# Three banks for the outputs of an attention, and the roots of the final norm on ScalarE

**Profiler page.** The page is one execution under the profiler, slowest core; times in us unless marked ns, Lnnn a source line. Parts: engine busy times, 40 slices in busy tenths (PEclk is TensorE's granted clock), DMA queues, the critical chain, the costliest instruction groups (busy, mean ns, idle before and its releaser), DMA issues.

```text
span 2826.6 us, 34708 instructions
## 1 busy us (share of the span) xinstructions
PE 2780.7 (98%) x13354; PEld 2268.8 (80%) x13354; DVE 1855.4 (66%) x2702; ACT 1537.7 (54%) x2658; POOL 185.5 (7%) x302
## 2 busy tenths in 40 slices
PE   8999999999999999999999999999999999999998
PEld 7887788888888888876888888788788788788786
DVE  6766776676567667666776776667754754746654
ACT  6547754654765465456654646665445444444443
POOL 1000100000000000015001001110100000000000
PEclk9999999999999999999999999999999999999999
DMA  8665466576546756661566675366655555655552
GB/s 261 232 213 185 142 218 245 188 235 210 185 141 211 252 186 229 218 204 47 189 222 228 216 260 190 118 211 224 239 204 189 202 190 191 209 192 170 195 186 90
DMA packets 358660, 559.40 MB, mean 198 GB/s; under 512 B 15680, under 2 KB 245056, under 8 KB 358240
## 3 DMA queue, kind: packets, MB, share of 16 engines
q1 hardware_dynamic: 350752, 535.02, 56.1%
q0 software_dynamic: 7600, 21.81, 2.3%
q10 hardware_dynamic: 144, 0.36, 0.0%
HBM read 556.03 MB, written 1.10 MB: 197 GB/s over the span
## 4 chain that ended last, share of the span: by engine, by line
PE 94%; DVE 3%; ACT 1%; issue 1%; POOL 0%; DMA 0%; SPq 0%; DVEq 0%; ACTq 0%; POOLq 0%
PE ps L698 39%; PE ps L788 27%; PE ps L704 20%; PE ps L668 4%; PE ps L869 1%; PE ps L900 1%; ACT SB L1576 1%; ACT JUNK L1432 0%; PE ps L757 0%; POOL ST L2455 0%; PE ps L910 0%; PE ps L877 0%; DVE XL L1884 0%; PE ps L845 0%; DMA RAW<-in_ffn_w_in 0%
## 5 line engine op out<-in xcount | busy, mean ns | idle before, releaser
L698 PE MATMUL ps<-HI,XH 128*128 128x512 f32 x2480 | 983.2, 396 | 3.0 <-DVE LO L1848 2.3
L698 PE MATMUL ps<-LO,XH 128*128 128x512 f32 x2480 | 968.0, 390 | 0.0
L1843 DVE TENSOR_TENSOR LO<-RAW,HI 128x1024 fp32r<-128x1024 f32 x468 | 569.0, 1224 | 341.6 <-ACT HI L1412 338.1
L704 PE MATMUL ps<-HI,XL 128*128 128x512 f32 x2480 | 767.5, 391 | 0.4
L1412 ACT ACTIVATE HI<-RAW 128x1024 fp32r<-128x1024 f32 x468 | 492.8, 1059 | 468.6 <-PE ps L788 314.1
L1848 DVE SCALAR_TENSOR_TENSOR LO<-RAW,GC,HI 128x512 fp32r<-128x512 f32 (+1 forms) x896 | 623.6, 746 | 188.8 <-ACT HI L1419 186.4
L1419 ACT ACTIVATE HI<-RAW,GC 128x512 fp32r<-128x512 f32 (+1 forms) x896 | 587.8, 714 | 153.7 <-PE ps L704 129.3
L704 PEld LDWEIGHTS ps<-HI,XL 128*128 128x128 f32 x2480 | 463.6, 188 | 107.9 <-DVE XL L1884 9.8
L698 PEld LDWEIGHTS ps<-HI,XH 128*128 128x128 f32 x2480 | 466.0, 188 | 100.5 <-DVE LO L1848 3.6
L698 PEld LDWEIGHTS ps<-LO,XH 128*128 128x128 f32 x2480 | 466.2, 188 | 92.0
L788 PE MATMUL ps<-HI,AH 128*128 128x512 f32 x856 | 266.3, 392 | 0.0
(11 more groups left out here) (217 smaller groups left out, 2058.4 us busy)
## 6 DMA issues: line engine op xcount, KB each, us to landing
RAW<-in_ffn_w_in SPq DMA_DIRECT2D x350, 512.0 KB, 4.6
RAW<-in_ffn_w_out SPq DMA_DIRECT2D x88, 1024.0 KB, 4.9
RAW<-in_w_ada SPq DMA_DIRECT2D x48, 1024.0 KB, 5.0
RAW<-in_w_in SPq DMA_DIRECT2D x44, 1024.0 KB, 5.0
RAW<-in_w_ffn_in SPq DMA_DIRECT2D x88, 512.0 KB, 4.6
RAW<-in_diff_w_in SPq DMA_DIRECT2D x24, 1024.0 KB, 5.0
RAW<-in_w_ffn_out SPq DMA_DIRECT2D x22, 1024.0 KB, 4.9
RAW<-in_moba_w_in SPq DMA_DIRECT2D x12, 1024.0 KB, 5.1
```

The costliest lines, as they stand in the source:

```text
L698: e.matmul(ps[:, b + t, 0:nw], XH[:, k, t * P:(t + 1) * P], q[s][:, c * nw:(c + 1) * nw], start=(k == 0 and q is HI), stop=False)
L704: i = e.matmul(ps[:, b + t, 0:nw], XL[:, k, t * P:(t + 1) * P], HI[s][:, c * nw:(c + 1) * nw], start=False, stop=(k == 7))
L1843: e.tensor_tensor(LO[n % NSPLIT][:, 0:w], RAW[t.buf][:, at[1] * w:(at[1] + 1) * w], HI[n % NSPLIT][:, 0:w].bitcast(F32), ALU.subtract).the ...
```

**Starting point.**

| what | before |
|---|---|
| median of three runs | 2828.41 us |
| profiled execution, its own time | 2828.45 us |
| its span | 2826.6 us |
| TensorE matmul busy | 2780.7 us (98%) |
| VectorE busy | 1855.4 us (66%) |
| ScalarE busy | 1537.7 us (54%) |
| GpSimd busy | 185.5 us (7%) |
| granted TensorE clock | 0.999 |

**Computes.**

```python
def rmsnorm(x, w):
    y = xf * lax.rsqrt(jnp.mean(xf * xf, axis=-1, keepdims=True) + EPS)
    return (y * w.astype(jnp.float32)).astype(x.dtype)

def diff_attention(...):          # 8 heads of 2 x 64, values of 128
    ...
        sc = jnp.einsum('bqhcd,bkhcd->bhcqk', qc, kc) * scale
        p = masked_probs(sc, pos[None, :] <= qpos[:, None])
        a = p[:, :, 0] - lam_full * p[:, :, 1]
        return jnp.einsum('bhqk,bkhe->bqhe', a.astype(v.dtype), v)
    o = rms_norm(o, subln_g, DIFF_SUBLN_EPS) * (1.0 - lambda_init)
    return o.reshape(B, S, H * DIFF_V_DIM) @ w_out

def second_block(...):
    for l in range(DEPTH_2):
        h = modulate(rmsnorm(x, norm1[l]), sh1, sc1)
        ...
        h2 = modulate(rmsnorm(x, norm2[l]), sh2, sc2)
        ...
    return rmsnorm(x, final_norm)
```

**Modification.** The outputs of a pair of the differential attention go to banks 6, 7 and 5 by turns, so TensorE waits for pair i - 3; the first product into bank 5 by the output projection waits for pair 5. In `modulated`, VectorE forms the mean square between the two halves of the weighting, not behind both, and ScalarE no longer splits one weight tile before the sums of squares of the first rows. For the final norm alone, VectorE takes a reciprocal of the mean square and ScalarE a square root of that; GpSimd drops out. ScalarE does one square root of a constant ahead of it.

```diff
+        s_rv = sem("s_rv")
...
+        def diff_bank(i):
+            return (6, 7, 5)[i % 3]
...
# TensorE
             def rows_of_outputs(st, w, hook, end0):
                 def ready(k, t):
+                    if (k, t) == (0, 0) and st.kind == "diff":
+                        e.wait_ge(s_o, st.c["o"] + 12)
...
                 def mixed(i):
                     e.wait_ge(s_pt, c["pt"] + i + 1)
-                    if i >= 2:
-                        e.wait_ge(s_o, c["o"] + (2 * (i - 1) if diff else i - 1))
-                    outputs(st, i, st.t["PT"], i % 2, 6 + i % 2, nj, P if diff else 64, value(i))
+                    if diff and i >= 3:
+                        e.wait_ge(s_o, c["o"] + 2 * (i - 2))
+                    elif not diff and i >= 2:
+                        e.wait_ge(s_o, c["o"] + i - 1)
+                    outputs(st, i, st.t["PT"], i % 2, diff_bank(i) if diff else 6 + i % 2, nj, P if diff else 64, value(i))
...
# ScalarE, modulated
-                split(w + 3)
+                if b.k == NK:
+                    e.wait_ge(s_const, 2)
+                    e.activation(stats_of(b.k, 1)[7], ONE[:, :], ACT.Sqrt)
                 row_squares(b, 0)
                 split(w + 4)
                 if b.k == NK:
-                    row_squares(b, 1)
+                    for t in range(2):
+                        if t == 1:
+                            row_squares(b, 1)
+                        r2 = stats_of(b.k, t)[7]
+                        e.wait_ge(s_rv, t + 1)
+                        e.activation(r2, r2, ACT.Sqrt).then_inc(s_pw, 1)
                     return
...
# VectorE, modulated
                     for h in range(2):
+                        if h == 1:
+                            e.wait_ge(s_sq, b.h_sq[t])
+                            e.tensor_scalar(v2, n0, n1, 1e-6, ALU.add, ALU.add).then_inc(s_pv, 1)
                         e.wait_ge(s_h, n["h"] + 2 * t + h + 1)
...
                         e.tensor_tensor(part(M[:, t, :], h), part(H[:, t, :], h), part(G[b.g.buf], h), ALU.mult
                                         ).then_inc(s_u, 1)
-                    e.wait_ge(s_sq, b.h_sq[t])
-                    e.tensor_scalar(v2, n0, n1, 1e-6, ALU.add, ALU.add).then_inc(s_pv, 1)
+                    if k == NK:
+                        e.wait_ge(s_pv, n["pv"] + t + 1)
+                        e.reciprocal(r2, v2).then_inc(s_rv, 1)
                     if t == 0:
                         split(w + 3)
                     e.wait_ge(s_pw, b.h_pw[t])
...
# GpSimd
-            modulated(bounds[NK])
```

More of the change, by code:

```diff
@@ L1621, in sums @@
                     for t in range(2):
-                        square(ps[:, 6 + i % 2, t * P:(t + 1) * P], ST[:, 32 + 6 * i + t:33 + 6 * i + t],
+                        square(ps[:, diff_bank(i), t * P:(t + 1) * P], ST[:, 32 + 6 * i + t:33 + 6 * i + t],
                                st.t["RC"][:, i, t, 0:1], s_eq)
@@ L2139, in in_place @@
                     for t in range(2):
-                        e.scalar_tensor_tensor(out=M[:, t, i * P:(i + 1) * P], in0=ps[:, 6 + i % 2, t * P:(t + 1) * P],
+                        e.scalar_tensor_tensor(out=M[:, t, i * P:(i + 1) * P], in0=ps[:, diff_bank(i), t * P:(t + 1) * P],
                                                scalar=r[:, t:t + 1], in1=SGN[:, :], op0=ALU.mult, op1=ALU.mult
```

**Estimate beforehand.** TensorE was taken to bound the program, the change acting where it waits: 1.8 us from two attentions, 0.8 us from four boundaries, nothing at the end, 2.6 us less in all, giving 2825.8 us, 8 in 10 between 2823.4 and 2828.0.

**Outcome.** About level: a run takes 0.4% less time than it did.

The changed kernel takes 2817.30 us (median of five runs, 2816.80 to 2818.45) against 2828.56 us of the kernel before beside it (2828.08 to 2829.05): 11.26 us less. The ratio is 0.996, with a 95% interval of 0.9947 to 0.9972. The profiled execution took 2817.14 us, its span is 2815.1 us, and the granted TensorE clock is 0.999 as before.

A forecast was written before the change was run, and what follows sets the result against it.

The forecast's parts named there:

- 1.8 us in two differential attentions: Two differential attentions: the last pair's product runs earlier and the projection waits for pair 5 itself, 0.9 us saved in each.
- 0.8 us at four boundaries between steps: Four modulated boundaries: the earlier mean square, set against ScalarE's later split of a tile, saves 0.2 us at each.
- even, 0.1 us either way: End of the program: mean square between the halves, then reciprocal and square root on another engine, costs as much as before.
- the move of the mean square between the halves of the weighting: Modulated boundaries: the mean square moves ahead of half of 1.28 us of weighting, so GpSimd's root overlaps that half.
- ScalarE's later split of a weight tile: Modulated boundaries: ScalarE splits a tile later, counted against the gain within the 0.2 us given to each boundary.
- the prediction's sign: Modulated boundaries: ScalarE splitting a tile later was counted as a cost, with no size of its own.
- The fear of the late split: Modulated boundaries, strongest way to the other side: ScalarE's late split holds up VectorE by about half a us at each.
- The step: Differential attentions: pair to pair the chain runs through ScalarE alone, 12.9 us of back-to-back work that keeps its length.
- the 0.91 us taken for the product: Differential attentions: length of the last pair's product, which started only after pair 5 was brought out; basis of 0.9 us each.
- The prediction's strongest case for a loss: Boundaries and tail: late split and table changes from square roots, 3 us lost against 1.8 us, 2829.6 us; no separate chance.

**Why the prediction was wrong.**

The prediction was 2825.8 us with a range of 2823.4 to 2828.0 us, and a chance of 0.06 for a gain above 0.2%; the time is 2817.30 us, 11.26 us or 0.40% below the kernel before. The direction was right, the size was not: 2.6 us were forecast, 1.8 us in two differential attentions, 0.8 us at four boundaries between steps, and nothing at the end. Read from the starts of the matmuls and from the end of the span, the two traces give 1.4 us, 4.6 us and 5.6 us.

**The main cause was missed: the end of GpSimd's list.** The prediction took the end of the program as a chain of operations behind the last product, in which one root replaces another, "even, 0.1 us either way". That chain did come out even, 11.05 us against 11.16 us. But the prediction put nothing down for the 8.54 us between the last VectorE operation and the end of the span. The store of the output is done within 2.7 us of it (SyncE's list ends at 2820.7); what lasts longer is GpSimd's closing drain, 9.35 us behind the end of its list at 2816.6. With the final root off GpSimd its list ends at 2625.3, the drain is hidden under matmuls, and 3.07 us are left between the last VectorE operation and the end. With a bare wait added that ends GpSimd's list late again, and no work on it, the changed kernel took 2822.27 us, 4.97 us more, with 7.5 us at the end: the late end of the list, not the root's own time, is the largest single part of the gain. What GpSimd does in these 9 us the runs don't show.

**The boundaries were mis-sized by a factor of six, and the split had the wrong sign at three of the four.** At a boundary VectorE weights the rows, forms their mean square from ScalarE's sums of squares, and scales them by GpSimd's root of it. The prediction gave each of four boundaries 0.2 us, by the move of the mean square between the halves of the weighting, and counted ScalarE's later split of a weight tile as a cost. The move was sized well: undone alone, it costs 0.21 to 0.26 us at each boundary by the starts of the matmuls (the one run of it took 2818.46 us, 1.16 us more, of which 0.47 us lie in an attention that it does not touch). The split was the gain. At three boundaries it had waited 5.8 us for a buffer that TensorE held, with the squares queued behind it, so that VectorE waited 1.08 us for the squares and the root came after that. With the split put back alone the kernel took 2820.93 us, 3.63 us more: 1.27 us later at each of these three, and 0.23 us earlier at the fourth, where the prediction's sign holds. The row that shows it was there before the change: VectorE's wait for the squares ahead of the mean square, 3.2 us in three places. The fear of the late split holding up VectorE by half a microsecond at each boundary did not come true in the changed kernel, where VectorE's part of the split starts 0.1 to 0.2 us after the weighting; with the mean square behind both halves VectorE does wait 0.41 us for it at the boundary at 2234 us.

**The attention was right in mechanism and a little over in size.** The step was that ScalarE binds from one pair of heads to the next, so that most of the 5.8 us that TensorE waits for outputs to be brought out would come back elsewhere, and only the product behind the last pair is won: 0.9 us in each of two attentions. By the starts of the matmuls it is 0.71 and 0.72 us. As forecast, the projection now starts as soon as VectorE has brought out the outputs of pair 5 (of 0 to 7), whose bank it takes, 0.10 us after that. But the 0.91 us taken for the product is the time to its modelled end; the projection's first matmul had started 0.66 us after the product's first. With two banks again the kernel took 2818.81 us in one run, 1.51 us more, 0.70 and 0.73 us in the two attentions, with all 5.8 us of the wait back; in the changed kernel the waits for the softmax's difference grew from 2.1 to 5.3 us.

**No table change in the tail.** The prediction's strongest case for a loss had the square roots bring table changes there. The change adds one table load to the program, at 2792.47 for 1.28 us, ahead of the last rows, where ScalarE then stands idle; the two square roots take 0.2 us each. The Trainium skill (ScalarE: Activation LUTs, What ACT_TABLE_LOAD costs) gives about 1283 ns for such a load, and the trace agrees.

**What to carry to other kernels.**

Account for all of the span, the time behind the last operation too: read when each engine's list ends, and let an engine whose closing is long finish early, even if its last operation is short; here a root of 0.56 us on GpSimd kept a closing drain of 9.35 us at the end of the program. A preparation that an engine does "while it waits" costs when its own buffer comes free late: look at what stands behind it in that engine's list, here sums of squares behind a split that had waited 5.8 us. What an engine waits for in many places is worth only what the chain that binds leaves of it: of TensorE's 5.8 us of waits for outputs in the attentions, removed by a third bank, a quarter showed in the time. And a change of one microsecond is read from the starts in a trace rather than from one run: here a clock that fell for 3 us made 0.47 us of 1.16 us.

**What the runs showed of the hardware.**

GpSimd's closing drain took 9.35, 9.94 and 8.88 us in the kernel before, in the changed kernel and in the one with a bare wait at the end of GpSimd's list, so whether the list ended with a root, 190 us before the end of the program, or with a wait; in the three other kernels, whose lists end as early as the changed kernel's, it took 10.59 to 10.90 us. Some of the spread goes when one counts from the end of the work still in hand when the drain starts, the root (2817.15) or the issue of the last transfer (2626.53): so counted the first two are 8.91 and 8.90 us, the three others 9.55 to 10.06 us. TensorE's took 4.27 us, VectorE's 0.92 us, ScalarE's 0.23 to 0.75 us and SyncE's 0.01 us in the same views.

GpSimd's root of 128 values takes 0.56 us while VectorE stands idle, 0.94 us beside the second half of the weighting, and 1.48 us beside VectorE's low part of the split, 1.22 us long; in the last two it starts 0.17 us after VectorE's operation and ends 0.4 us after it. By the Trainium skill (SBUF — State Buffer, Who interferes with whom) a VectorE operation with two inputs in SBUF and a GpSimd operation that reads SBUF exclude each other through a shared port; both VectorE operations here have two such inputs, and the trace agrees. Where the root started first, 0.33 us ahead of VectorE's part of the split, with the mean square behind both halves, neither took longer (0.57 and 1.23 us), though they overlap for 0.24 us in the profile. So the move of the mean square ahead of a half of the weighting overlaps less than the durations promise: 0.24 us for the second rows at the boundary behind the first retention mixer (8.40 us from scaling to scaling before, 8.16 us after), where the half itself adds 0.60 us.
